# Moving half of the early modulation rows from TensorE to VectorE inside a state-space scan

## The chip, the cores and the metric

The kernel runs on one core of a Trainium2 chip, in one launch, all in fp32 or in fp32 split in two parts. The metric is device time in microseconds of that core; the kernel before took 3451.58 us, the median of three runs (3449.02 to 3452.08).

## The reference

Two transformer blocks on 256 tokens of width 2048. The change touches the beginning of the first block and one small product that belongs to the second. Cut to what matters:

```python
xn = rmsnorm(h, norm1_g)                      # 256 x 2048
z  = xn @ w_in                                # q, k, v, o, gates, u
# S5: 64 groups of 16 channels, 64 complex states each
xr, xi = u @ bbr, u @ bbi                     # inputs of the scan
s[t] = a * s[t-1] + x[t]                      # complex, a constant in t
y  = Re(s) @ c_re - Im(s) @ c_im + d * u
...
mod = silu(c) @ w_ada + b_ada                 # 2048 -> 6 * 2048, one row, second block
```

The kernel sees `mod` as 24 rows of 512 numbers. Each row is a sum over 2048 values of silu(c), so each needs 4 MB of `w_ada`. The first 12 rows are computed during the scan, the others much later.

## The kernel before

The whole of it is one function, `build`, with closures for each engine, synchronised by hand with semaphores; every engine runs its own list in program order.

**Slabs.** Weights arrive as slabs of 512 rows by 512 columns (1 MB). SyncE (SP) issues them in the fixed order of the list `front` (L209) and waits before each until the slab that held its slot has been used (`slot_free`, L305). Ring slots are four, six in the scan (L245).

**Before the scan.** TensorE turns x, multiplies the eight slabs of u (`u_slabs`, L713), and turns parameters and u. VectorE computes the parameters, biases the gates (L998) and copies u out of PSUM (L1003, four copies, which the scan's first inputs wait for). GpSimd builds small tables (L655 to L668) and then `tables(c)` (L563): six instructions of 128x1024 that make the rotation table of a chunk; two tables are kept, so `tables(c)` for c of 2 or more waits for the states of chunk c-2 (`s_st`, L676).

**The scan, eight chunks.** For chunk c TensorE runs `projection(3c)`, `outputs(c-1)`, `projection(3c+1)`, `inputs(c+1)`, `projection(3c+2)`. A projection is one slab of q, k or v (`whole_slab`, L363) followed by two slabs of `w_ada` (`modulate_slab`, L459, with 32 columns of `spread` as the weights, accumulated in PSUM bank 5). VectorE, per chunk (L1023 to L1048): eight products with one input in PSUM and one in SBUF (L1030, L1031), which release the next `inputs`; two sums (L1034, L1035), eight scans (L1039) and four products (L1043 to L1046), all with two inputs in SBUF, the last of which releases `outputs(c)` and the table after next; then `take_outputs(c-1)` (L1018, one input in PSUM). At the end VectorE copies bank 5 out (L1051), and a barrier of all engines follows.

The later rows of `mod` are already summed by VectorE in the second block.

Of the kernel before, what the change touches and what calls it, by code (L numbers as in the profile page):

```python
# [15 lines left out]
P = 128  # L16
NB = 512
# [12 lines left out]
def build(nc, a, out):  # L30
    T, D = a["x"].shape[1:]
    TT = T // P
    KD = D // P
# [4 lines left out]
    DH = W // H  # L38
# [31 lines left out]
    with ctx:  # L70
# [126 lines left out]
        ROWS = NMOD * OB  # L197
        IN_BLOCKS = 4 * W // NB
        ROWS_S5 = 12
        FIRST_LATER = ROWS_S5  # L200
        FIRST_FFN = ROWS - OB
        ROWS_MIX = FIRST_FFN - FIRST_LATER
        ADA_BEFORE = [x * 4 * ROWS_S5 // (3 * SC) for x in range(3 * SC + 1)]

        def ada_slabs(lo, hi):
            return [("ada", n // 4, n % 4) for n in range(lo, hi)]

        front = [("in", C_U + b * NB, j) for b in range(2) for j in range(4)]
        for x in range(3 * SC):  # L209
# [33 lines left out]
            first_slab.append(first_slab[-1] + s.n)  # L243

        WIDE, S0 = SLOTS + 2, place_of["in", 0, 0]  # L245
        WIDE_END = S0 + (4 * (ROWS_S5 + IN_BLOCKS - 2)) // (2 * WIDE) * 2 * WIDE
        more_slots = []

        QUERY_EXTRA = {4: WIDE, 5: WIDE + 1, 6: WIDE + 2, 7: WIDE + 3, 12: WIDE, 13: WIDE + 1}
# [265 lines left out]
        row = place.take(24, P)  # L515
        cw_at = place.at
        cw_row = place.take(P)
        assert place.at <= kept_at
        u_nat = view(pool[:, turned_at:turned_at + TT * SC * P], [TT, SC * P])
        over_x = Places(res_)  # L520
        scanned, out_re = over_x.take(2, TC, T), over_x.take(2, TC, T)
# [57 lines left out]
                                         sem("s5_outputs_taken"))  # L579
        s_proj, s_v5 = sem("qkv_taken"), sem("s5_vector_step")  # L580
        O0 = place_of["in", (IN_BLOCKS - 2) * NB, 0]
        with nc.Block() as block:
            @block.sync
            def _(sp):
                x_tiles = a["x"][0].rearrange("(t p) d -> t p d", p=P)
                R = row[0:TILES]
                sp.dma_start(gain_lines, a["norm1_g"][0].rearrange("(k p) -> k p", p=P)).then_inc(s_rows, 16)
                sp.dma_start(res[:, 0, :], x_tiles[0]).then_inc(s_xt[0], 16)
                sp.dma_start(res[:, 1, :], x_tiles[1]).then_inc(s_xt[1], 16)
                sp.dma_start(R[:, 0, :], a["s5_lambda_re"][0].rearrange("(j g) p -> j (g p)", g=2)).then_inc(s_par, 16)  # L590
                sp.dma_start(R[:, 1, :], a["s5_lambda_im"][0].rearrange("(j g) p -> j (g p)", g=2)).then_inc(s_par, 16)
                sp.dma_start(R[:, 23, 0:2], a["s5_log_dt"][0].rearrange("(j g) -> j g", g=2)).then_inc(s_par, 16)
                for m in range(SLOTS):
                    issue(sp, FRONT, m, m)
                for i, n in enumerate(("s5_c_re", "s5_c_im")):
                    sp.dma_start(c_nat[i], a[n][0].rearrange("g h p -> (g h) p").rearrange("(c q) p -> q c p", q=P))\
                      .then_inc(s_cl_, 16)
                sp.dma_start(c_row, a["c_2"][0].rearrange("(k p) -> p k", p=P), allow_slow_non_contiguous=True)\
                  .then_inc(s_cl, 16)
                sp.wait_ge(s_wz, 1)  # L600
                sp.dma_start(wg[:, :, 0:2 * H], w_in[:, C_GATES:C_U].rearrange("(k p) n -> p k n", p=P)).then_inc(s_wg, 16)
                for i, n in enumerate(("s5_b_re", "s5_b_im")):
                    sp.dma_start(b_raw[i], a[n][0].rearrange("(j g) p h -> (g p) j h", g=2)).then_inc(s_bl, 16)
                sp.dma_start(gate_b, a["b_gates"][0].partition_broadcast(P)).then_inc(s_late, 16)
                sp.dma_start(glu_nat, a["s5_glu_w"][0].rearrange("g h k -> (g h) k").rearrange("(c q) k -> q c k", q=P))\
                  .then_inc(s_late, 16)
                sp.dma_start(d_col, a["s5_d"][0].rearrange("g h -> (g h)").rearrange("(c q) -> q c", q=P),
                             allow_slow_non_contiguous=True).then_inc(s_late, 16)
                sp.dma_start(cw_row[0:CW * QC, :], a["conv_qk_w"][0].rearrange("i (c p) -> (i c) p", p=P))\
                  .then_inc(s_late, 16)  # L610
                stream_on(sp, U0, U0 + 8)
                sp.wait_ge(s_late, 64)
                sp.wait_ge(s_prt, 1)
                stream_on(sp, S0, O0)

            @block.gpsimd
            def _(g):
                def constants():
# [3 lines left out]
                    def then(ins):  # L622
# [3 lines left out]
                    g.memset(stat[:, 8:10], 1.0).then_inc(s_one, 1)  # L626
                    g.memset(wg, 0.0).then_inc(s_wz, 1)
                    g.memset(spread, 0.0).then_inc(s_sz, 1)
                    g.memset(ident[:, :], 0.0)
                    g.memset(ones[:, :], 1.0)  # L630
                    g.memset(upto[:, :], 1.0)
                    g.memset(maskG, 1.0)
                    g.memset(maskB, 1.0)
                    then(g.memset(causal[:, :], 0.0))
                    g.affine_select(out=ident[:, :], in_=ident[:, :], compare_op=ALU.not_equal, fill=1.0, base=0,
                                    pattern=[[-1, P]], channel_multiplier=1)
                    g.affine_select(out=upto[:, :], in_=upto[:, :], compare_op=ALU.is_ge, fill=0.0, base=0,
# [33 lines left out]
                def other_tables():  # L671

                    g.wait_ge(s_bm, 1)
                    for c in range(1, SC):
                        if c >= 2:
                            g.wait_ge(s_st, c - 1)  # L676
                        tables(g, c)

                constants()
# [4 lines left out]
            def _(pe):  # L684
# [74 lines left out]
                def s5():  # L759
# [12 lines left out]
                    def outputs(c):  # L772
# [9 lines left out]
                                                        start=n == 0, stop=n == len(terms) - 1)  # L782
                        last.then_inc(s_yp, 1)

                    def projection(x):

                        b, j = divmod(x, 4)
                        if j == 0 and b:
                            pe.wait_ge(s_proj, 2 * b)
                        whole_slab(pe, place_of["in", b * NB, j], [(ps[6 + t][:, :], t) for t in range(TT)], 4 * j,  # L790
                                   j == 0, j == 3)
                        for n in range(ADA_BEFORE[x], ADA_BEFORE[x + 1]):
                            r, j = divmod(n, 4)
                            modulate_slab(pe, place_of["ada", r, j], r, j, 5, n == 0, n == ADA_BEFORE[-1] - 1)

                    pe.wait_ge(s_cbc, 8)
                    pe.wait_ge(s_cs, 1)
# [19 lines left out]
            def _(act):  # L817
# [50 lines left out]
                def s5():  # L868

                    for b in range(IN_BLOCKS - 2):  # L870
                        act.wait_ge(slabs_used, place_of["in", b * NB, 3] + 1)
                        for t in range(TT):
                            if b < 4:
                                dst, src = nat[:, t, b * NB:(b + 1) * NB], ps[6 + t][:, :]
# [11 lines left out]
            def _(dve):  # L886
                def norm1():
# [20 lines left out]
                    then(nc.vector.tensor_scalar(stat[:, 2:2 + TT], stat[:, 0:TT], 1.0 / D, EPS, ALU.mult, ALU.add))  # L908
                    dve.wait_ge(s_rt, 1)
                    then(nc.vector.reciprocal(stat[:, 6:6 + TT], stat[:, 4:4 + TT]))  # L910

                def parameters():

# [83 lines left out]
                    for t in range(TT):  # L997
                        last = v.scalar_tensor_tensor(zg[:, t, :], ps[5][:, T + t * 8:T + t * 8 + 2 * H], rms[t], gate_b,  # L998
                                                      ALU.mult, ALU.add)
                    last.then_inc(s_zg, 1)  # L1000
                    for n in range(4):
                        dve.wait_ge(s_upe, n + 1)
                        v.tensor_copy(uT[:, 2 * n:2 * n + 2, :].rearrange("p k t -> p (k t)"), ps[n][:, :]).then_inc(s_uc, 1)  # L1003

                def s5():
# [12 lines left out]
                        v.scalar_tensor_tensor(uT[:, c, :], uT[:, c, :], d_col[:, c:c + 1], ps[4][:, 0:T],  # L1018
                                               ALU.mult, ALU.add).then_inc(s_yd, 1)

                    then(v.memset(v_aug[:, :, :, DH:DH + 1], 1.0))
                    for c in range(SC):
                        tab = tables_[c % 2]  # L1023
                        dve.wait_ge(s_xp, c + 1)
# [21 lines left out]
                        v.tensor_tensor(out_im[:, 1], scanned[:, 1], tab[:, 0], ALU.mult).then_inc(s_st, 1)  # L1046
                        if c:
                            take_outputs(c - 1)  # L1048
                    take_outputs(SC - 1)
                    dve.wait_ge(slabs_used, place_of["ada", FIRST_LATER - 1, 3] + 1)  # L1050
                    v.tensor_copy(mod_acc, ps[5][:, :])  # L1051
# [2672 lines left out]
```

## Time and profile before

| | |
|---|---|
| median of three runs | 3451.58 us |
| the profiled execution | 3452.86 us, span 3451.1 us |
| TensorE, VectorE, GpSimd busy over the span | 76%, 71%, 31% |
| mean granted TensorE clock | 0.874 of full speed |
| the scan (first projection to last `w_ada` slab) | 75.45 to 311.94 us |

Times in the rows below are us from the start of the span. A timeline row gives start, duration, engine, line, operation, output and inputs, and how many instructions are merged; in brackets the idle time before and what ended it. Durations of instructions that overlap in the pipeline reach into their successor, so the pace is read from start to start. A window row gives the window and its length, then busy time and instruction count of TensorE (PE), its weight loads, VectorE (DVE), ScalarE (ACT) and GpSimd (POOL), the granted TensorE clock as a share of full speed, the mean busy share of the DMA engines and GB/s. The row of a source line gives count, shortest, median and longest duration in ns, first and last start, and the form.

### The profile page before, as it was taken

To read this page: it belongs to the slowest core of one execution; us is meant where nothing else is said; L and a number is where in the kernel's file an instruction comes from. 1 tells how busy PE (TensorE), PEld (TensorE's weight loads), DVE (VectorE), ACT (ScalarE), POOL (GpSimd) and SP (SyncE) were. 2 spreads that over 40 slices of the span, in tenths; PEclk is the share of its full clock that TensorE was granted. 3 is DMA by queue.
4 is the path that set the end of the run, shared out by engine and by line. 5 is a ranking of instruction groups with operands and counts; after the bars stand their busy time and mean duration, and the time that the engine had idled before them with its cause. 6 is when DMAs were issued, how large, how long until landed. Compare 5 with 4: busy or idle time off the path is not lost. (4 is left out here: it accounts for less than half of the span.)

```text
span 3451.1 us, 27040 instructions
## 1 busy us (share of the span) xinstructions
PE 2616.9 (76%) x10347; PEld 1780.9 (52%) x10347; DVE 2466.5 (71%) x2533; ACT 828.5 (24%) x794; POOL 1077.7 (31%) x652
## 2 busy tenths in 40 slices
PE   9999999624160700025558999999999999999999
PEld 4344574201020200002225888788788788888887
DVE  3865648889999999987776877689666544444565
ACT  2002231100000100000003333365434433333333
POOL 6440007577868688876561000000000000000000
PEclk9999999867575855557778999999999999999999
DMA  7996459999999999999997998454666555555775
GB/s 220 321 322 232 170 184 394 410 422 422 422 420 421 399 422 422 422 422 422 422 422 267 327 320 282 141 165 158 205 204 249 171 190 189 188 190 187 265 268 186
DMA packets 329842, 1023.36 MB, mean 297 GB/s; under 512 B 33528, under 2 KB 34056, under 8 KB 263052
## 3 DMA queue, kind: packets, MB, share of 16 engines
q1 hardware_dynamic: 255836, 484.97, 41.3%
q0 software_dynamic: 73904, 537.04, 37.5%
q8 instruction: 63, 1.03, 0.1%
q14 instruction: 39, 0.32, 0.0%
HBM read 1015.08 MB, written 6.86 MB: 296 GB/s over the span
## 5 line engine op out<-in xcount | busy, mean ns | idle before, releaser
L401 DVE TENSOR_TENSOR slab_low<-ring,slab_high 128x2048 fp32r<-128x2048 f32 x220 | 504.3, 2292 | 489.1 <-ACT slab_high L394 489.0
L394 ACT CAST slab_high<-ring 128x2048 fp32r<-128x2048 f32 x284 | 542.3, 1910 | 893.0 <-PE bank L380 722.8
L1915 POOL DMA_INDIRECT pool<-in_peer_u,pool x239 | 493.3, 2064 | 303.9 <-DVE pool L1641 202.0
L1691 DVE CUSTOM_DVE_ANT_0 pool<-pool,nat 128x2048 f32<-128x2048 f32 x235 | 535.1, 2291 | 44.0 <-DMA pool<-in_peer_u,pool 42.1
L378 PE MATMUL bank<-slab_high,left_high 128*128 128x512 f32 x1408 | 551.8, 392 | 9.4 <-DVE res L1729 4.0
L380 PE MATMUL bank<-slab_high,left_low 128*128 128x512 f32 x1408 | 549.6, 390 | 0.0
L379 PE MATMUL bank<-slab_low,left_high 128*128 128x512 f32 x1408 | 549.3, 390 | 0.0
L2426 PE MATMUL bank<-pool,causal 128*128 128x512 f32 x288 | 182.8, 794 | 415.1 <-ACT causal L2106 324.0
L1702 DVE SCALAR_TENSOR_TENSOR res<-pool,res 128x2048 f32<-128x2048 f32 x169 | 397.4, 2351 | 104.6 <-DMA pool<-in_peer_v,pool 90.8
L1915 POOL DMA_INDIRECT pool<-in_peer_v,pool x241 | 389.1, 1614 | 217.7 <-PE bank L2426 113.2
L2426 PEld LDWEIGHTS bank<-pool,causal 128*128 128x128 f32 x288 | 71.2, 258 | 527.2 <-issue 353.9
L2426 PE MATMUL bank<-pool,upto 128*128 128x512 f32 x288 | 192.8, 832 | 196.6 <-DMA pool<-in_peer_v,pool 110.3
L378 PEld LDWEIGHTS bank<-slab_high,left_high 128*128 128x128 f32 x1408 | 265.4, 188 | 68.5 <-DVE res L1729 4.9
L380 PEld LDWEIGHTS bank<-slab_high,left_low 128*128 128x128 f32 x1408 | 265.2, 188 | 55.3
L379 PEld LDWEIGHTS bank<-slab_low,left_high 128*128 128x128 f32 x1408 | 265.4, 188 | 54.7
L369 PE MATMUL bank<-ring,left_scratch 128*128 128x512 f32 x640 | 283.3, 596 | 0.4 <-DMA ring<-in_w_in 0.4
L2426 PEld LDWEIGHTS bank<-pool,upto 128*128 128x128 f32 x288 | 74.3, 270 | 314.7 <-issue 224.9
L401 DVE TENSOR_TENSOR ring_low<-ring,slab_high 128x2048 fp32r<-128x2048 f32 x64 | 146.4, 2292 | 82.3 <-ACT slab_high L394 81.3
L369 PEld LDWEIGHTS bank<-ring,left_scratch 128*128 128x128 f32 x640 | 119.1, 190 | 148.6 <-issue 147.4
L2547 PE MATMUL bank<-slab_high,left_high 128*128 128x512 f32 x384 | 153.0, 398 | 7.6 <-ACT slab_low_scratch L2521 3.5
L2549 PE MATMUL bank<-slab_high,left_low 128*128 128x512 f32 x384 | 150.1, 391 | 0.0
L2548 PE MATMUL bank<-ring_low,left_high 128*128 128x512 f32 x384 | 150.1, 391 | 0.0
(619 smaller groups left out, 3188.4 us busy)
## 6 DMA issues: line engine op xcount, KB each, us to landing
ring<-in_w_in SPq DMA_DIRECT2D x148, 1024.0 KB, 5.1
ring<-in_w_ffn_in SPq DMA_DIRECT2D x88, 1024.0 KB, 5.0
ring<-in_w_ffn_out SPq DMA_DIRECT2D x44, 1024.0 KB, 5.1
ring<-in_w_out SPq DMA_DIRECT2D x32, 1024.0 KB, 5.1
nat<-in_w_ada SPq DMA_DIRECT2D x64, 512.0 KB, 5.6
ring<-in_w_ada SPq DMA_DIRECT2D x24, 1024.0 KB, 8.3
pool<-in_w_ada SPq DMA_DIRECT2D x24, 1024.0 KB, 8.6
left_scratch<-in_w_ada SPq DMA_DIRECT2D x32, 512.0 KB, 5.7
```

Of the source, the lines that this page charges most:

```text
L369: last = nc.tensor.matmul(o, raw_left[:, k0 + k, t * P:(t + 1) * P], slot(g)[:, k, :], start=start and k == 0, stop=stop and k == KS - 1)
L378: nc.tensor.matmul(o, lh, high[:, part, k, :], start=first, stop=False)
L379: nc.tensor.matmul(o, lh, low[:, part, k, :], start=False, stop=False)
L380: last = nc.tensor.matmul(o, ll, high[:, part, k, :], start=False, stop=final)
L394: nc.scalar.copy(high[:, n % PARTS], ring[:, g % SLOTS]).then_inc(high_done, 1)
L401: eng.tensor_tensor(dst, ring[:, g % SLOTS], high[:, n % PARTS].bitcast(F32), ALU.subtract)\
L1691: v.tensor_tensor_reduce(out=row, in0=row, in1=nat[:, t, :], scale=1.0, scalar=0.0, op0=ALU.mult, op1=ALU.add, accum_out=actv[:, t, m:m + ...
L1702: v.scalar_tensor_tensor(res[:, t, :], home(q, m), actv[:, t, m:m + 1], res[:, t, :], ALU.mult, ALU.add).then_inc(s_free, 1)
L1915: g.indirect_dma_start(dst, None, a[table][0], bass.IndirectOffsetOnAxis(idx[:, t, n:n + 1], 0))\
L2426: last = nc.tensor.matmul(ps[k][:, :], diagonals[sums_done(q, n) % 2], home(q, n)[:, k * NB:(k + 1) * NB], start=n == pe_rows[t][0], stop= ...
L2547: nc.tensor.matmul(o, lh, hi, start=first, stop=False)
L2548: nc.tensor.matmul(o, lh, ring_low[:, g % SLOTS, k, :], start=False, stop=False)
```

## The change

Six of the twelve early rows leave TensorE. Their 24 MB come as 48 pieces of 128 rows by 1024 columns (512 KB, two mod rows at once). VectorE multiplies each piece by one column of silu(c) and adds it to a running sum (one instruction of 128x1024 per piece), and TensorE folds each of three sums over the partitions with two matmuls. Each projection is left with one `w_ada` slab. SP issues 16 pieces before the scan and 5 per chunk in the scan (2 in the seventh, none in the eighth); VectorE takes the first 16 between the gates' bias and the copies of u, the others after `take_outputs`. A piece is issued when the piece before it in the same place has been added. GpSimd's `tables(c)` waits for `inputs(c-1)` as well. ScalarE waits for pieces in two places, and a memset moves.

```diff
+        ROWS_DVE = 6
+        ROWS_PE = ROWS_S5 - ROWS_DVE
-        ADA_BEFORE = [x * 4 * ROWS_S5 // (3 * SC) for x in range(3 * SC + 1)]
+        ADA_BEFORE = [x * 4 * ROWS_PE // (3 * SC) for x in range(3 * SC + 1)]
...
+        homes_scan = left_homes + [v_flat[:, 2 * NB:4 * NB]]
+        PIECES, AT_ONCE = ROWS_DVE // 2 * KD, KD
+        PER_CHUNK = (5, 5, 5, 5, 5, 5, 2, 0)
+        piece_home = [h % 8 if h < AT_ONCE else (0, 1, 6, 7, 8)[(h - AT_ONCE) % 5] for h in range(PIECES)]
+        before_piece = [max([x for x in range(h) if piece_home[x] == piece_home[h]], default=-1) for h in range(PIECES)]
+        chunk_pieces = [AT_ONCE + sum(PER_CHUNK[:c]) for c in range(SC + 1)]
+        FOLD_AT = {3: 0, 13: 1, 22: 2}
...
             def _(sp):
-                stream_on(sp, U0, U0 + 8)
+                def piece(h):
+                    pair, k = divmod(h, KD)
+                    if before_piece[h] >= 0:
+                        sp.wait_ge(s_pd, before_piece[h] + 1)
+                    sp.dma_start(home_at[piece_home[h]], w_ada[k * P:(k + 1) * P, pair * 2 * NB:(pair + 1) * 2 * NB])\
+                      .then_inc(piece_landed(h)[0], 16)
+                sp.wait_ge(s_step, 1)
+                for h in range(6):
+                    piece(h)
+                stream_on(sp, U0, U0 + 4)
+                sp.wait_ge(s_bm, 1)
+                piece(6)
+                sp.wait_ge(s_gpe, 1)
+                sp.wait_ge(s_cs, 1)
+                piece(7)
+                for n in range(4, 8):
+                    stream_on(sp, U0 + n, U0 + n + 1)
+                    for h in range(8 + 2 * (n - 4), 10 + 2 * (n - 4)):
+                        piece(h)
-                stream_on(sp, S0, O0)
+                for c in range(SC):
+                    ahead = S0 + max(c - 1, 0) * per_chunk
+                    stream_on(sp, ahead, ahead + per_chunk if c else ahead)
+                    for h in range(chunk_pieces[c], chunk_pieces[c + 1]):
+                        piece(h)
+                stream_on(sp, S0 + (SC - 1) * per_chunk, O0)
...
             def _(g):
+                    g.memset(one_column, 0.0)
+                    g.memset(one_column[:, 31:32], 1.0)
...
                         if c >= 2:
                             g.wait_ge(s_st, c - 1)
+                            g.wait_ge(s_xp, c)
                         tables(g, c)
...
+                    def fold_pair(pair):
+                        pe.wait_ge(s_pd, KD * (pair + 1))
+                        for i in range(2):
+                            r = 2 * pair + i
+                            last = nc.tensor.matmul(ps[5][32 * i:32 * i + 32, :], one_column[:, 31 - r:63 - r],
+                                                    pair_sums[pair % 2][:, i * NB:(i + 1) * NB], start=False, stop=False)
+                        last.then_inc(s_fold, 1)
...
+                        if b == 0:
+                            act.wait_ge(s_pd, AT_ONCE)
+                        if b == 4:
+                            act.wait_ge(s_pd, chunk_pieces[SC - 2])
...
+                def pieces(lo, hi):
+                    for h in range(lo, hi):
+                        pair, k = divmod(h, KD)
+                        part, c, into = home_at[piece_home[h]], spread[:, k, 31:32], pair_sums[pair % 2]
+                        dve.wait_ge(*piece_landed(h))
+                        if k == 0:
+                            if pair >= 2:
+                                dve.wait_ge(s_fold, pair - 1)
+                            ins = nc.vector.tensor_scalar(into, part, c, None, ALU.mult)
+                        else:
+                            dve.wait_ge(s_pd, h)
+                            ins = nc.vector.scalar_tensor_tensor(into, part, c, into, ALU.mult, ALU.add)
+                        ins.then_inc(s_pd, 1)
...
                     last.then_inc(s_zg, 1)
+                    dve.wait_ge(s_cs, 1)
+                    pieces(0, AT_ONCE)
...
-                    then(v.memset(v_aug[:, :, :, DH:DH + 1], 1.0))
...
+                        if c == SC - 2:
+                            dve.wait_ge(s_fold, 2)
+                            v.memset(v_aug[:, :, :, DH:DH + 1], 1.0)
+                        pieces(chunk_pieces[c], chunk_pieces[c + 1])
                     take_outputs(SC - 1)
```

## Rows read from the trace of the kernel before

**Rows 1.** Windows: engines, clock and DMA before the scan and in it.

```profile
12.00:75.45 63.45, 63.40 (x218) 31.04 (x218) 27.35 (x78) 13.54 (x26) 38.15 (x60) 1.00 0.68 189
75.45:311.94 236.49, 236.49 (x1154) 95.07 (x1152) 159.00 (x188) 7.60 (x12) 87.55 (x41) 1.00 0.89 318
```

**Rows 2.** Timeline of TensorE: last u slabs, then one chunk of the scan.

```profile
43.53 13.98 PE L369 MATMUL bank<-ring,left_scratch 128*128 128x512 f32 x32
...
174.09 7.13 PE L369 MATMUL bank<-ring,left_scratch 128*128 128x512 f32 x16
181.15 1.92 PE L464 MATMUL bank<-ring,pool 128*32 128x512 f32 x16
183.00 1.15 PE L768 MATMUL bank<-pool 32*128 32x256 f32 x16
184.08 7.13 PE L369 MATMUL bank<-ring,left_scratch 128*128 128x512 f32 x16
...
201.80 1.05 PE L781 MATMUL bank<-res,pool 128*32 128x256 f32 x16
...
203.64 7.13 PE L369 MATMUL bank<-ring,left_scratch 128*128 128x512 f32 x16
```

**Rows 3.** Timeline of VectorE: copies of u, first chunk, last instruction before the barrier.

```profile
74.34 2.48 DVE L1003 COPY pool<-bank 128x512 f32<-128x512 f32 x4 [30.27 <-PE bank L755]
...
85.60 0.69 DVE L1030 TENSOR_TENSOR pool<-bank,pool 128x512 f32<-128x512 f32 x1 [8.76 <-issue]
...
90.51 1.23 DVE L1034 TENSOR_TENSOR pool<-pool,res 128x1024 f32<-128x1024 f32 x1
...
98.85 1.22 DVE L1044 SCALAR_TENSOR_TENSOR res<-res,pool 128x1024 f32<-128x1024 f32 x1
...
312.02 0.69 DVE L1051 COPY pool<-bank 128x512 f32<-128x512 f32 x1 [8.44 <-PE bank L464]
```

**Rows 4.** Timeline of VectorE: second chunk, end of the rotation to the outputs taken.

```profile
106.67 0.68 DVE L1031 TENSOR_TENSOR res<-bank,parts_scratch 128x512 f32<-128x512 f32 x1
107.39 1.88 DVE L1034 TENSOR_TENSOR pool<-pool,res 128x1024 f32<-128x1024 f32 x1
109.19 2.94 DVE L1035 TENSOR_TENSOR pool<-pool,res 128x1024 f32<-128x1024 f32 x1
112.17 8.93 DVE L1039 TENSOR_TENSOR_SCAN res<-pool 128x256 f32<-128x256 f32 x8
...
125.69 0.47 DVE L1018 SCALAR_TENSOR_TENSOR pool<-pool,bank 128x256 f32<-128x256 f32 x1
```

**Rows 5.** One source line: the eight scans of the second chunk.

```profile
L1039 DVE TENSOR_TENSOR_SCAN res<-pool x8: 657/658/2767, 112.2 to 120.4; 128x256 f32<-128x256 f32 x8
```

**Rows 6.** Timeline of GpSimd: the second table and part of the third.

```profile
72.82 1.93 POOL L569 TENSOR_TENSOR parts_scratch<-parts_scratch 128x1024 f32<-128x1024 f32 x1
...
82.78 2.36 POOL L574 TENSOR_TENSOR parts_scratch<-parts_scratch 128x1024 f32<-128x1024 f32 x1
102.49 1.93 POOL L569 TENSOR_TENSOR pool<-parts_scratch 128x1024 f32<-128x1024 f32 x1 [17.35 <-DVE parts_scratch L1046]
...
108.14 2.91 POOL L572 TENSOR_TENSOR parts_scratch<-parts_scratch 128x1024 f32<-128x1024 f32 x1
111.13 3.24 POOL L573 TENSOR_TENSOR pool<-pool,parts_scratch 128x1024 f32<-128x1024 f32 x1
```

**Rows 7.** Timeline of SP: issues of slabs before the scan.

```profile
31.57 19.47 SPq L311 DMA_DIRECT2D ring<-in_w_in  x5
...
72.15 0.37 SPq L311 DMA_DIRECT2D ring<-in_w_in  x1
```

**Rows 8.** Window in which slabs 4 to 7 land.

```profile
36.00:38.00 2.00, 2.00 (x6) 0.94 (x5) 1.90 (x4) 0.00 (x0) 1.96 (x4) 1.00 1.05 406
```

**Rows 9.** Timeline of TensorE, second half: equal groups after waits of different length.

```profile
666.21 3.67 PE L2426 MATMUL bank<-parts_scratch,upto 128*128 128x512 f32 x8 [2.30 <-DMA parts_scratch<-in_peer_v,pool]
673.65 6.22 PE L2426 MATMUL bank<-parts_scratch,causal 128*128 128x512 f32 x8 [3.77 <-DMA parts_scratch<-in_peer_v,pool]
```

More of the change, by code:

```diff
@@ L202, in build @@
         ROWS_MIX = FIRST_FFN - FIRST_LATER
-        ADA_BEFORE = [x * 4 * ROWS_S5 // (3 * SC) for x in range(3 * SC + 1)]
+        ADA_BEFORE = [x * 4 * ROWS_PE // (3 * SC) for x in range(3 * SC + 1)]
         def ada_slabs(lo, hi):
-            return [("ada", n // 4, n % 4) for n in range(lo, hi)]
+            return [("ada", ROWS_DVE + n // 4, n % 4) for n in range(lo, hi)]
         front = [("in", C_U + b * NB, j) for b in range(2) for j in range(4)]
@@ L517, in build, with piece_landed @@
         cw_row = place.take(P)
+        one_column = place.take(64)
         assert place.at <= kept_at
+        v_flat = v_aug.rearrange("p t h d -> p (t h d)")
+        left_homes = [aTs[:, KD * T + i * 2 * NB:KD * T + (i + 1) * 2 * NB] for i in (2, 3, 0, 1)]
+        nat_homes = [nat_[:, i * 2 * NB:(i + 1) * 2 * NB] for i in range(4)]
+        homes_first = left_homes[0:2] + nat_homes + left_homes[2:4]
+        homes_scan = left_homes + [v_flat[:, 2 * NB:4 * NB]]
+        PIECES, AT_ONCE = ROWS_DVE // 2 * KD, KD
+        PER_CHUNK = (5, 5, 5, 5, 5, 5, 2, 0)
+        piece_home = [h % 8 if h < AT_ONCE else (0, 1, 6, 7, 8)[(h - AT_ONCE) % 5] for h in range(PIECES)]
+        home_at = homes_first + homes_scan[4:]
+        before_piece = [max([x for x in range(h) if piece_home[x] == piece_home[h]], default=-1) for h in range(PIECES)]
+        chunk_pieces = [AT_ONCE + sum(PER_CHUNK[:c]) for c in range(SC + 1)]
+        pair_sums = [row[:, 16:24, :].rearrange("p r q -> p (r q)"), v_flat[:, 0:2 * NB]]
+        s_pl = [sem(f"modulation_piece_landed{i}") for i in range(len(home_at))]
+        s_pd, s_fold = sem("modulation_pieces_added"), sem("modulation_pairs_folded")
+        FOLD_AT = {3: 0, 13: 1, 22: 2}
+        assert chunk_pieces[-1] == PIECES and len(FOLD_AT) == ROWS_DVE // 2 and row.shape[1] == 24
+        def piece_landed(h):
+            return s_pl[piece_home[h]], 16 * sum(piece_home[x] == piece_home[h] for x in range(h + 1))
         u_nat = view(pool[:, turned_at:turned_at + TT * SC * P], [TT, SC * P])
@@ L793, in projection @@
                             r, j = divmod(n, 4)
-                            modulate_slab(pe, place_of["ada", r, j], r, j, 5, n == 0, n == ADA_BEFORE[-1] - 1)
+                            if x in FOLD_AT and n == ADA_BEFORE[x]:
+                                fold_pair(FOLD_AT[x])
+                            modulate_slab(pe, place_of["ada", ROWS_DVE + r, j], ROWS_DVE + r, j, 5, n == 0,
+                                          n == ADA_BEFORE[-1] - 1)
                     pe.wait_ge(s_cbc, 8)
```

3 lines of the change are left out of this document (2 added, 1 removed).

## The prediction, made before the changed kernel had run

> **What bounds the kernel now.** I read the windows first. In the scan TensorE is busy for 236.49 of 236.49 us at full clock, VectorE for 159.0, GpSimd for 87.6, and the DMA engines for 0.89 of their time; before the scan TensorE is full as well, while the DMA moves only 189 GB/s [rows 1]. So up to 311.94 us TensorE alone sets the end, and there is room to load ahead of the scan. The timeline of TensorE gives the prices there: a projection steps by 7.06 us (174.09 to 181.15), its two `w_ada` slabs by 1.85 (181.15 to 183.00), `inputs` by 1.08, `outputs` by 1.84, a chunk by 29.55 (174.09 to 203.64) [rows 2]. The timeline of VectorE then shows what it has left. Undisturbed, a chunk takes it 16.9 us: the rotation 4.9 (85.60 to 90.51), the rest 12.0, until the states are out and the third table starts at 102.49 [rows 3, 6].
>
> The second chunk is the row that matters. GpSimd makes a table beside it. The rotation, with one input in PSUM, keeps its pace (0.68). The instructions with two inputs in SBUF do not: the second sum takes 2.94 instead of 1.2, one scan 2.77 instead of 0.66, and the eight scans 8.93 [rows 4, 5]. GpSimd's products stretch too, from 1.93 to 2.91 [rows 6]. The starts fit an exchange one by one: a GpSimd instruction, then a VectorE one, and so on (sum ends about 109.3, GpSimd's L572 runs to 111.05, the next sum to 112.13, L573 to 114.37). From rotation start at 102.47 to the start of L1018 at 125.69 it is 23.2 us instead of 16.9, so one table costs 6.3 even when 4.9 of rotation cover its beginning.
>
> **The change, part by part.**
>
> TensorE. 24 slabs go, one per projection, 0.93 each (half of 1.85): -22.2. Three folds of two small matmuls come; no row has them, the nearest is one slab of four, so 0.9 each (0 to 1.9): +2.8. If TensorE stayed the bound, this would be the result, about -19.
>
> DMA bytes are the same 24 MB; 8 MB move ahead of the scan. Six pieces (3.1 MB) are issued at 31.57, ahead of slabs 4 to 7 [rows 7]. At the 406 GB/s of that stretch [rows 8] they take 7.8 us; starting about 33.5 and with slab 4's 2.6 behind them, slab 4 lands near 44.3, and TensorE wants it at 43.53 [rows 2]: +0.8 (0 to 2.5). The Trainium skill's page "SBUF — State Buffer" (Summary: rules for kernel authors) says to reckon with about 358 GB/s from HBM. By that the stall would be 2.1 us instead of 0.8; the trace's 406 is above it and stands.
>
> The first 16 additions. Pieces 14 and 15 are issued behind slab 11, which waits for TensorE to use slab 7 (72.15 before [rows 7], now some 73). Their 2.1 MB take 5.2 us at the same rate after 1.5 to 2 of start-up, so piece 15 lands about 80. GpSimd is making tables then, so each of the two additions waits for one of its instructions: piece 15 is added near 85. The four copies of u (2.48 [rows 3]) are queued behind it on VectorE, `inputs(0)` behind those, and the rotation of chunk 0 starts about 89 (86 to 91) instead of 85.60.
>
> GpSimd. Its tables are pushed on by the same exchange, about 1 for each of 15 two-input additions (2.91 less 1.93 [rows 6]): the second table runs from about 87 to beyond 100 instead of 72.8 to 85.1. So chunk 0, undisturbed before, now meets it. The rotation covers two to three instructions, the other three cost some 6 us.
>
> The additions in the scan. One costs 1.2 alone, the price of L1044, the same operation on the same shape, with a constant where the addition has a column as its scalar [rows 3]. VectorE reaches the five right after the states and `take_outputs` (0.47 [rows 4]); the end of those states is what releases `tables(c+2)`. Both engines start together. If an addition exchanges as the sum of [rows 4] did, it takes its own 1.1 and a GpSimd instruction of 1.9 to 2.35: about 3.0, so five take 15 instead of 6. No row shows this operation beside GpSimd; the bounds are 1.2 alone and 3.3 (1.1, and the 2.2 that the long scan of 2.77 waited). I take 3.0, since the nearest rows, a sum and a scan with two inputs in SBUF, both wait. The rotation that follows covers the sixth GpSimd instruction. A chunk then takes 16.9 + 0.4 + 15 = 32.2 us of VectorE, against 29.55 now. The Trainium skill's page "SBUF — State Buffer" (Who interferes with whom) makes it a rule: any VectorE instruction with two SBUF inputs blocks with a GpSimd one that reads SBUF, for the whole instruction. The trace agrees for sums and scans (2.94 and 2.77); for the addition no run here shows it, and by this rule the second rival would fall away.
>
> The new wait on `s_xp`. `tables(c)` now also waits for `inputs(c-1)`. Those follow the rotation of chunk c-2, 12 us ahead of its states, so the wait does not bind while VectorE is late; cost 0. If TensorE were the late one, it would move the table off the additions onto rotation and sums (first rival). Nothing is queued behind it on GpSimd but tables.
>
> SP. Slabs 18 and on are queued behind pieces that wait for VectorE's additions. The first lands some 6 us after the last addition of a chunk, about when TensorE wants it. A late one costs nothing as long as TensorE waits for rotations anyway (about 5 us per chunk); its outputs have some 15 us of slack against VectorE.
>
> Waits of ScalarE: 0. TensorE reaches the slabs before them later than VectorE the pieces, since the fifth column block stands behind `inputs(7)`, which needs rotation 6; were they late, the next block's projection would wait for its banks. The moved memset and GpSimd's two at the start: 0. They lie beside TensorE's scan and under the landing of x; without that cover each is a fraction of a microsecond.
>
> **The sum**, along VectorE: rotation 0 at 89; chunk 0: 16.9 + 6 + about 12 (five additions, the first one free of waiting) = 35, to 124; chunks 1, 2, 4, 5 at 32.2: 252.8; chunk 3, whose first addition is a one-input product, 29: 281.8; chunk 6 with two additions and no table left, 16.9 + 0.4 + 2.5 = 19.8: 301.6; chunk 7 16.7: 318.3. Then `take_outputs` 0.4, outputs 1.84, the last projection 7.06, one slab 0.93, the copy 0.69 [rows 3]: 329 instead of 312.71, +16. All that follows the barrier moves with it. The profiled execution took 3452.86, 1.3 above the median of the runs; 3452.9 + 16 - 1.3 gives 3467.
>
> One thing on top. TensorE now waits. After a wait of 3.77 us a group took 6.22 instead of 3.67, after 2.30 it did not [rows 9]. That costs nothing inside the scan, where TensorE has slack, and 0 to 2.6 at the last outputs.
>
> Bounds: 25 to 27 additions beside tables at 2.8 to 3.3 make -5 to +8; the start -3 to +2; the clock 0 to +2.6. So +8 to about +28.
>
> **The rivals.**
>
> First, the new wait does its work: TensorE is late enough for tables to start with the rotation. Then a chunk costs 16.9 + 0.4 + 6.3 for additions + 6.3 for the table = 29.9; the sum comes to about 321, +9, 3460. For it: in the later chunks of before, VectorE waited for TensorE. Against: rotation 0 already starts late, and each such chunk still exceeds TensorE's 26.8 (29.55 less 3 times 0.93).
>
> Second, the one on the other side: additions do not exchange with GpSimd, and five take 6.3 us. VectorE needs 23.6 per chunk and TensorE 26.8, so TensorE stays the bound: 0.8 - 22.2 + 2.8 = -18.6, 3433. It decides where the mean of VectorE's first six chunks falls below 29.4, the length at which the sum equals 312.7. For it: no row shows this instruction beside GpSimd. Against: all others with two SBUF inputs wait.
>
> Third, slabs behind waiting pieces come later than I reckon, or TensorE's clock falls each chunk so that it becomes the bound: 2 to 3 us more in each of six chunks on top of the forecast, +30 or more, 3482.
>
> **How the numbers follow.** Forecast 0.66, first rival 0.12, second 0.17, third 0.05. The range takes the forecast's bounds and most of the first rival: 3454 to 3479; the second and the third are left out. A measurement of this kernel can tell about 0.2%, 6.9 us. Faster: the second rival and a sliver, 0.18. Same: about half of the first and the forecast's low end, 0.13. Slower: the rest, 0.69.
>
> **What would show it.** Right: additions during a table at a mean near 3 us, 1.2 without one; tables starting at the end of states; TensorE waiting for VectorE's rotation some 5 us per chunk; VectorE's chunk near 32; the barrier near 328. Wrong: additions of 1.2 to 1.3 us beside GpSimd, TensorE without gaps and the barrier near 294; or a changed time behind the barrier, which I take as constant.

## The result and the profile after

The changed kernel takes 3470.6 us (median of 5 runs, 3468.22 to 3471.7) against 3451.58 (5 runs, 3449.02 to 3453.72) for the kernel before: ratio 1.0052, interval 1.0041 to 1.0062. It is slower by about 19 us. The profiled execution took 3471.7 with a span of 3470.0; before, the span was 3451.1.

The barrier divides the loss. The copy that ends in front of it ran until 312.71 before [rows 3] and until 330.06 + 0.69 = 330.75 now: +18.04. From there to the end of the span it was 3451.1 - 312.71 = 3138.39 and is 3470.0 - 330.75 = 3139.25: +0.86. So nearly all of it happened in the scan. The windows of the changed kernel, with the columns of [rows 1] (start and end, length, then busy time of PE, PEld, DVE, ACT and POOL, granted clock, DMA share, GB/s), for the scan (from 0.69 us behind the start of the first projection at 76.49), the last `outputs`, the first transposes behind the barrier, and a longer stretch there:

```profile
77.18:330.06 252.88, 229.25 (x971) 93.71 (x970) 234.35 (x225) 7.36 (x12) 126.57 (x46) 0.95 0.76 271
318.36:321.50 3.14, 3.14 (x32) 1.58 (x32) 0.00 (x0) 0.00 (x0) 0.00 (x0) 0.58 0.43 168
...
332.05:335.10 3.05, 3.05 (x17) 3.05 (x17) 2.69 (x5) 3.01 (x5) 0.00 (x0) 0.57 0.57 177
...
331.80:345.00 13.20, 13.13 (x56) 8.98 (x57) 10.64 (x26) 9.69 (x14) 0.15 (x1) 0.87 0.23 63
```

VectorE's busy time went from 159.00 to 234.35 us, GpSimd's from 87.55 to 126.57. TensorE lost work and is idle for 252.88 - 229.25 = 23.6 us; it was never idle before [rows 1]. The DMA is below its rate of before. Busy time alone does not say what sets the end; the timelines do. VectorE's, with the first rotation of each of the first four chunks at L1114 and the additions at L992 (the product that begins a sum is L989); the columns are start, length, engine, line, operation, tile, count and the wait ahead:

```profile
83.69 2.47 DVE L1088 COPY pool<-bank 128x512 f32<-128x512 f32 x4
...
88.38 0.69 DVE L1114 TENSOR_TENSOR pool<-bank,pool 128x512 f32<-128x512 f32 x1 [2.22 <-POOL pool L597]
...
111.53 0.75 DVE L989 TENSOR_SCALAR pool<-left_scratch,pool 128x1024 f32<-128x1024 f32 x1
...
123.66 0.68 DVE L1114 TENSOR_TENSOR pool<-bank,parts_scratch 128x512 f32<-128x512 f32 x1
...
155.32 0.68 DVE L1114 TENSOR_TENSOR pool<-bank,pool 128x512 f32<-128x512 f32 x1
...
160.22 1.23 DVE L1118 TENSOR_TENSOR pool<-pool,res 128x1024 f32<-128x1024 f32 x1
...
171.96 0.47 DVE L1103 SCALAR_TENSOR_TENSOR pool<-pool,bank 128x256 f32<-128x256 f32 x1
172.35 11.43 DVE L992 SCALAR_TENSOR_TENSOR pool<-left_scratch,pool 128x1024 f32<-128x1024 f32 x4
183.89 3.18 DVE L992 SCALAR_TENSOR_TENSOR pool<-pool 128x1024 f32<-128x1024 f32 x1
186.99 0.68 DVE L1114 TENSOR_TENSOR pool<-bank,parts_scratch 128x512 f32<-128x512 f32 x1
...
204.02 2.83 DVE L992 SCALAR_TENSOR_TENSOR pool<-left_scratch,pool 128x1024 f32<-128x1024 f32 x1
206.77 2.41 DVE L989 TENSOR_SCALAR pool<-left_scratch,pool 128x1024 f32<-128x1024 f32 x1
...
317.74 0.47 DVE L1103 SCALAR_TENSOR_TENSOR pool<-pool,bank 128x256 f32<-128x256 f32 x1
330.06 0.69 DVE L1139 COPY pool<-bank 128x512 f32<-128x512 f32 x1 [7.95 <-PE bank L466]
```

From rotation to rotation it is 35.28 us for chunk 0 (88.38 to 123.66), 31.66 for chunk 1 and 31.67 for chunk 2 (155.32 to 186.99). From 88.38 to the end of the row at 317.74 VectorE has no idle time: each instruction begins as the one before ends. Where the 31.67 go is seen in chunk 2: 16.6 us from 155.32 to 171.96, 0.4 for the outputs, and 14.6 from 172.35 to 186.99 for five additions, 2.9 each. GpSimd beside them, with the end of its first table and the start of its third ahead:

```profile
85.93 2.34 POOL L597 TENSOR_TENSOR pool<-pool,parts_scratch 128x1024 f32<-128x1024 f32 x1
...
111.75 2.32 POOL L592 TENSOR_TENSOR pool<-parts_scratch 128x1024 f32<-128x1024 f32 x1 [8.84 <-issue]
...
172.18 1.93 POOL L592 TENSOR_TENSOR pool<-parts_scratch 128x1024 f32<-128x1024 f32 x1 [14.55 <-DVE parts_scratch L1130]
174.06 2.91 POOL L593 TENSOR_TENSOR parts_scratch<-parts_scratch 128x1024 f32<-128x1024 f32 x1
176.93 2.90 POOL L594 TENSOR_TENSOR pool<-parts_scratch 128x1024 f32<-128x1024 f32 x1
...
185.94 3.36 POOL L597 TENSOR_TENSOR pool<-pool,parts_scratch 128x1024 f32<-128x1024 f32 x1
```

The table starts with VectorE's additions, when the last states are out (L1130). The five additions end at 187.07, while its sixth instruction runs; that one goes on to 189.30, under the next rotation. Each step of one engine is a step of the other: 2.87 us from 174.06 to 176.93. The one-line view gives lowest, median and highest ns of one instruction, the first and last start and the shape:

```profile
L992 DVE SCALAR_TENSOR_TENSOR pool<-left_scratch,pool x22: 2759/2764/2830, 112.4 to 275.5; 128x1024 f32<-128x1024 f32 x22
L992 DVE SCALAR_TENSOR_TENSOR pool<-pool x6: 2759/3180/3181, 121.0 to 278.4; 128x1024 f32<-128x1024 f32 x6
...
L989 DVE TENSOR_SCALAR pool<-left_scratch,pool x3: 746/801/2406, 44.7 to 206.8; 128x1024 f32<-128x1024 f32 x3
```

TensorE now is the engine that waits. Its row in the view of waits (total, times, longest) from 70 to 330 us, for the rotation:

```profile
PE bank L820 <- DVE res L1115: 16.2, 6, 5.3
```

and its timeline in chunks 0 and 1 and at the end of the scan (L820 is `inputs`, L833 `outputs`, L371 a projection, L466 a `w_ada` slab):

```profile
86.21 1.15 PE L820 MATMUL bank<-pool 32*128 32x256 f32 x16 [1.62 <-DVE pool L1088]
...
128.58 2.09 PE L820 MATMUL bank<-pool 32*128 32x256 f32 x16 [5.34 <-DVE res L1115]
130.60 9.06 PE L371 MATMUL bank<-pool,left_scratch 128*128 128x512 f32 x16
...
160.24 1.15 PE L820 MATMUL bank<-pool 32*128 32x256 f32 x16 [1.74 <-DVE res L1115]
162.10 8.66 PE L371 MATMUL bank<-pool,left_scratch 128*128 128x512 f32 x16 [0.71 <-DMA pool<-in_w_in]
...
318.36 1.53 PE L833 MATMUL bank<-res,pool 128*32 128x256 f32 x16 [4.07 <-DVE pool L1103]
319.59 2.00 PE L833 MATMUL bank<-parts_scratch,pool 128*32 128x256 f32 x16
321.52 7.48 PE L371 MATMUL bank<-pool,left_scratch 128*128 128x512 f32 x16
328.93 1.07 PE L466 MATMUL bank<-pool 128*32 128x512 f32 x8
```

A projection that took 7.13 [rows 2] takes 9.06 after a wait of 5.34. Inside the scan TensorE has the time to lose; at 318.36 it has not, and the slower `outputs` go into the result.

### The profile page after: what moved, and what is told of

Same layout as the page of the kernel before. It is cut to its first block and busy times, and to the rows that moved or that the text cites. A ratio compares the mean times of both kernels' runs of the same rounds, so it can differ in the third digit from the quotient of the medians.

```text
span 3470.0 us, 26804 instructions
## 1 busy us (share of the span) xinstructions
PE 2603.1 (75%) x10167; PEld 1779.6 (51%) x10167; DVE 2559.1 (74%) x2581; ACT 828.5 (24%) x794; POOL 1136.0 (33%) x654
## 5 line engine op out<-in xcount | busy, mean ns | idle before, releaser
L2003 POOL DMA_INDIRECT pool<-in_peer_v,pool x241 | 398.0, 1651 | 208.3 <-PE bank L2514 107.3
L2514 PE MATMUL bank<-pool,upto 128*128 128x512 f32 x288 | 182.4, 792 | 196.5 <-DMA pool<-in_peer_v,pool 111.9
L371 PE MATMUL bank<-ring,left_scratch 128*128 128x512 f32 x512 | 226.5, 596 | 0.6 <-ACT nat L947 0.4
L371 PEld LDWEIGHTS bank<-ring,left_scratch 128*128 128x128 f32 x512 | 95.7, 190 | 119.5 <-issue 117.8
```

The source lines that it names most:

```text
L371: last = nc.tensor.matmul(o, raw_left[:, k0 + k, t * P:(t + 1) * P], slot(g)[:, k, :], start=start and k == 0, stop=stop and k == KS - 1)
L2003: g.indirect_dma_start(dst, None, a[table][0], bass.IndirectOffsetOnAxis(idx[:, t, n:n + 1], 0))\
L2514: last = nc.tensor.matmul(ps[k][:, :], diagonals[sums_done(q, n) % 2], home(q, n)[:, k * NB:(k + 1) * NB], start=n == pe_rows[t][0], stop= ...
```

## The experiments

The theory: VectorE's chain sets the end of the scan, because each addition with both inputs in SBUF gives way to one GpSimd instruction. Against it stood that the new wait of the tables costs the time, that additions are simply dear, that late slabs or TensorE's clock set it, or that the late copies of u do. Times of before are the median of the runs beside each experiment: 3452.37 (the first four), 3451.14 (the next three), 3453.18 (the last two).

**No tables beside the additions.** Tables 2 to 7 are left out; one small memset stands for each, and the scan goes on with old values.

```diff
                         if c >= 2:
                             g.wait_ge(s_st, c - 1)
                             g.wait_ge(s_xp, c)
-                        tables(g, c)
+                            g.memset(tab_tmp[0][:, 0:1], 0.0).then_inc(s_tab, 1)
+                            g.wait_ge(s_tab, c + 1)
+                        else:
+                            tables(g, c)
```

> The changed kernel with GpSimd's tables 2 to 7 left out (a memset of one column signals in their place, so the rotations of chunks 2 to 7 use an old table). Theory (VectorE's additions lose time only because they exchange one by one with GpSimd's table instructions): from chunk 1 on every addition takes about 1.27 us, VectorE needs 16.9 + 0.4 + 6.3 = 23.6 per chunk, less than TensorE's 27, so TensorE is the bound again; the last copy before the barrier ends near 297 instead of 330.75 (before: 312.71) and the time is about 3437. Rival (the additions themselves, or the transfers of the pieces, are too slow whatever GpSimd does): the copy ends above 320 and the time stays above 3460.

Measured: 3440.95 us, ratio to before 0.9967 (0.9953 to 0.9981). VectorE's rows: the additions in the one-line view, and the copy ahead of the barrier in the timeline.

```profile
L995 DVE SCALAR_TENSOR_TENSOR pool<-left_scratch,pool x21: 1272/1284/1287, 134.8 to 260.0; 128x1024 f32<-128x1024 f32 x21
```

```profile
299.27 0.69 DVE L1142 COPY pool<-bank 128x512 f32<-128x512 f32 x1 [7.57 <-PE bank L466]
```

The same additions fall from 2.76 to 1.28 us and the barrier comes 30.8 us earlier than in the changed kernel (299.96 against 330.75). GpSimd's tables are what made them dear. The 3 us missing to the expected 297 match TensorE's wait of 2.9 for the copies of u, which stand behind the sixteenth addition on VectorE: once TensorE is the bound again, that wait counts.

**Additions cut to one column.** The 45 additions add one column of a piece instead of 1024, so the modulation rows are not computed; the instructions, waits, transfers and tables stay.

```diff
-                            ins = nc.vector.scalar_tensor_tensor(into, part, c, into, ALU.mult, ALU.add)
+                            ins = nc.vector.scalar_tensor_tensor(into[:, 0:1], part[:, 0:1], c, into[:, 0:1], ALU.mult, ALU.add)
```

> The changed kernel with the additions cut to one column (45 of 48; the three first products of a sum stay whole), so that the sums are left out; transfers, waits, folds and tables stay. Theory: GpSimd is no longer held up ahead of the scan and VectorE not in it, TensorE is the bound from the start; last copy before the barrier near 295, time about 3436. Rival (the order of transfers on SP or the folds cost the time): the copy ends above 310, time above 3450.

Measured: 3437.39 us, 0.9962 (0.9948 to 0.9976), the barrier's copy ending at 295.88. Without VectorE's work TensorE is the bound, and the saving of the slabs is real: 312.71 - 295.88 = 16.8 us. That is close to the -18.6 of the second rival. The rows of L992, in the one-line view and then one of them without a table beside it in the timeline, hold something that the expectation did not have:

```profile
L992 DVE SCALAR_TENSOR_TENSOR pool<-left_scratch,pool x22: 1692/1778/1781, 103.0 to 240.6; 128x1 f32<-128x1 f32 x22
```

```profile
261.72 0.21 DVE L992 SCALAR_TENSOR_TENSOR pool<-left_scratch,pool 128x1 f32<-128x1 f32 x1
```

An instruction on one column, 0.21 us alone, takes 1.78 beside a table. The loss is 1.57 us for one column and 1.48 for 1024 (2.76 against 1.28): it goes with the GpSimd instruction, however little VectorE has to do.

**One input in SBUF.** From the 17th piece on, the additions become sums over a piece's own columns: as many columns read from the piece, one input. The last two running sums are thereby left out.

```diff
-                            ins = nc.vector.scalar_tensor_tensor(into, part, c, into, ALU.mult, ALU.add)
+                            if h < AT_ONCE:
+                                ins = nc.vector.scalar_tensor_tensor(into, part, c, into, ALU.mult, ALU.add)
+                            else:
+                                ins = nc.vector.tensor_reduce(into[:, 0:1], part, AX, ALU.add)
```

> The changed kernel with the additions of the scan (pieces 16 and on) replaced by a sum along each row of the piece, an instruction that reads as much but has one input in SBUF instead of two; the running sums are left out. Tables stay. Theory (the second SBUF input is what makes an addition wait for GpSimd): these take about 1.2 us each also while a table is made, no GpSimd instruction is stretched by them, a chunk of VectorE falls to about 24 and TensorE is the bound; last copy near 297, time about 3437. Rival (any VectorE instruction on SBUF of this length exchanges with GpSimd): they take near 3 us as the additions did, the copy ends near 330, time about 3470.

Measured: 3442.27 us, 0.9972 (0.996 to 0.9983); the copy ends at 300.73. VectorE in the one-line view, and GpSimd in the timeline at the same time:

```profile
L995 DVE TENSOR_REDUCE pool<-left_scratch x24: 1202/1220/1221, 111.5 to 262.1; 128x1 f32<-128x1024 f32 x24
```

```profile
161.50 1.94 POOL L593 TENSOR_TENSOR parts_scratch<-parts_scratch 128x1024 f32<-128x1024 f32 x1
```

Beside a full table the reduction keeps 1.22 us and GpSimd keeps 1.94. So neither a busy GpSimd nor 1024 columns read is enough. The reduction also writes only one column, but so did the additions cut to one column, and they waited: for this addition the second input in SBUF makes the difference. It is not the only way to wait, as the one-input product of chunk 3 shows below. The Trainium skill's page "SBUF — State Buffer" (Who interferes with whom) says that on trn2 `tensor_reduce` never contends, while an instruction with two SBUF inputs does with a GpSimd instruction that reads SBUF; this run (1.22) and the changed kernel (2.76) agree.

**Without the new wait.** The tables no longer wait for `inputs(c-1)`.

```diff
                             g.wait_ge(s_st, c - 1)
-                            g.wait_ge(s_xp, c)
                         tables(g, c)
```

> The changed kernel without GpSimd's new wait for the last chunk's inputs. Theory (the wait never binds, since the inputs it names are done some 12 us before the states that GpSimd waits for anyway): the same time as the changed kernel within 2 us, about 3470, last copy before the barrier within 0.5 us of 330.75. Rival (the wait puts tables late, or saves some contention): a difference of 5 us or more either way.

Measured: 3469.91 us, 1.005 (1.0033 to 1.0067), the copy ending at 330.54 against 330.75. The wait costs nothing here, and does nothing.

**Tables after the additions.** The tables wait for a chunk's last addition instead, which puts them beside rotation, sums and scans: the first rival, made to happen.

```diff
-                            g.wait_ge(s_xp, c)
+                            g.wait_ge(s_pd, chunk_pieces[c - 1])
```

> The changed kernel with GpSimd's new wait put on the additions of chunk c-2 instead of the inputs of chunk c-1, so that a table starts when the additions are done, together with the next rotation. Theory (a table costs VectorE only what the rotation does not cover): an addition of the scan takes 1.27 us, the rotation covers two and a half table instructions, the sums and the first scans lose about 6.3 us as in the second chunk of before; chunks 1 to 5 take 29.9 instead of 31.6, so the last copy before the barrier ends near 320 to 323 and the time is about 3461. Rival (the exchange costs one table per chunk wherever it starts): no change, 3470, copy near 330.

Measured: 3465.86 us, 1.0039 (1.0024 to 1.0055); the copy ends at 325.82, less of a gain than expected. VectorE:

```profile
141.04 5.44 DVE L992 SCALAR_TENSOR_TENSOR pool<-left_scratch,pool 128x1024 f32<-128x1024 f32 x4
...
152.69 2.13 DVE L1118 TENSOR_TENSOR pool<-pool,res 128x1024 f32<-128x1024 f32 x1
154.74 2.94 DVE L1119 TENSOR_TENSOR pool<-pool,res 128x1024 f32<-128x1024 f32 x1
```

Four additions now take 5.44 instead of 11.43, and the two sums behind the rotation 2.13 and 2.94 instead of 1.2 each; the eight scans behind them take 8.89 instead of 4.77. A chunk (L1118 to the next L1118, 152.69 to 183.24) is 30.55 instead of 31.67. The exchange was moved, not removed: rotation covers only the first instructions of a table, as it did before [rows 4, 6].

**Four rows instead of six.** VectorE takes four rows, TensorE eight: three pieces per chunk in place of five.

```diff
-        ROWS_DVE = 6
+        ROWS_DVE = 4
...
-        PER_CHUNK = (5, 5, 5, 5, 5, 5, 2, 0)
+        PER_CHUNK = (3, 3, 3, 3, 4, 0, 0, 0)
...
-        FOLD_AT = {3: 0, 13: 1, 22: 2}
+        FOLD_AT = {3: 0, 16: 1}
```

> Four rows instead of six on VectorE: 16 pieces ahead of the scan, then 3, 3, 3, 3, 4 in chunks 0 to 4, two folds. Theory: three additions beside a table cost 9 us, a chunk of VectorE takes 16.9 + 0.4 + 9 + about 1 = 27.3, under TensorE's 28 (29.55 less 16/8 slabs of 0.93 and 0.1 for the folds), so TensorE is the bound but for a short wait at the second inputs; it saves 16 slabs of 0.93 (14.9), less folds 1.0, less the stalls ahead of the scan 2.7 and 1.4 at the second inputs: last copy near 303, time about 3443, faster than before. Rival (any addition in the scan pays its exchange in full): each of 16 additions costs 1.9 us more, the copy ends above 312.

Measured: 3444.85 us, 0.9982 (0.9973 to 0.9991); the copy ends at 303.52. The additions are as dear as ever (2.76 beside a table), but three of them fit: VectorE's chunk of 27.1 us is now shorter than TensorE's 27.8, and TensorE waits only once in the scan, 1.6 us for the copies of u.

**Two rows, all ahead of the scan.** No addition is left in the scan at all.

```diff
-        ROWS_DVE = 6
+        ROWS_DVE = 2
...
-        PER_CHUNK = (5, 5, 5, 5, 5, 5, 2, 0)
+        PER_CHUNK = (0,) * SC
...
-        FOLD_AT = {3: 0, 13: 1, 22: 2}
+        FOLD_AT = {3: 0}
...
-                            dve.wait_ge(s_fold, 2)
+                            dve.wait_ge(s_fold, 1)
```

> Two rows on VectorE, all 16 pieces ahead of the scan, none in it, one fold. Theory: the part ahead of the scan costs what it did in the changed kernel (stalls of 1.0 and 1.6 us of TensorE, second table late), the scan gains 8 slabs of 0.93 less one fold of 0.5; last copy near 308, time about 3448. Rival (the part ahead is what made the change slow): copy above 313, time above 3453.

Measured: 3453.9 us, 1.0002 (0.9993 to 1.0012); the copy ends at 312.90. This expectation missed. TensorE at the start of the scan:

```profile
88.04 1.29 PE L820 MATMUL bank<-pool 32*128 32x256 f32 x16 [3.71 <-DVE pool L1088]
89.26 8.64 PE L371 MATMUL bank<-ring,left_scratch 128*128 128x512 f32 x16
```

With one slab less to do between the copies' last release and `inputs(0)`, and the copies still behind sixteen additions, TensorE waits 3.71 us, and the next two groups take 8.64 and 1.29 instead of 7.13 and 1.15. Eight slabs saved (0.85 each: a step of 1.0 for one slab left instead of 1.85 for two) are 6.8 us; the wait of 3.71, the slower groups (1.65), a later start of 0.78 and 0.85 for the fold (a slab with the fold and `outputs` steps by 3.57, without it by 2.72) take 7.0 back, which leaves the 0.19 measured. The rival's signs (above 313 and 3453) are all but met, so with two rows the part ahead of the scan eats what the slabs save. That it is not what made the changed kernel slow is shown by the next run.

**Copies of u ahead of the last four early additions**, with six rows and with four. The edit is the same in both; the second has the edit of four rows as well.

```diff
-                    pieces(0, AT_ONCE)
+                    pieces(0, 12)
                     for n in range(4):
                         dve.wait_ge(s_upe, n + 1)
                         v.tensor_copy(uT[:, 2 * n:2 * n + 2, :].rearrange("p k t -> p (k t)"), ps[n][:, :]).then_inc(s_uc, 1)
+                    pieces(12, AT_ONCE)
```

> The changed kernel with VectorE's four copies of u put ahead of the last four of the 16 early additions, so that TensorE no longer waits for them at the first inputs. Theory (in the changed kernel VectorE's chain sets the end, from the first rotation, which waits for GpSimd's first table): no change, last copy before the barrier within 1 us of 330.75, time about 3470. Rival (TensorE's wait at the first inputs is on the path): the copy ends 1.6 to 3 us earlier.

> Four rows on VectorE with the same move of the copies of u. Theory (with four rows TensorE sets the end, so its wait of 1.6 us at the first inputs, 3.7 in the two-row kernel, is on the path): the wait goes, part of it comes back at the second inputs, where VectorE is late; last copy near 302.5 instead of 303.5, time 3443 to 3444. Rival (all of it comes back there): 303.5, 3445.

Measured with six rows: 3470.81 us, 1.0054 (1.0038 to 1.0069), the copy ending at 330.71. TensorE's wait at the first inputs is gone and the end has not moved, so that wait was not what the changed kernel paid for: VectorE does the same work in another order. With four rows: 3442.58 us, 0.9971 (0.996 to 0.9982). The windows of the scan and the copy ahead of the barrier, with four rows:

```profile
77.00:302.00 225.00, 224.72 (x1036) 91.59 (x1034) 209.29 (x208) 7.69 (x13) 116.43 (x46) 1.00 0.81 292
```

```profile
302.13 0.69 DVE L1140 COPY pool<-bank 128x512 f32<-128x512 f32 x1 [8.44 <-PE bank L466]
```

TensorE is busy for 224.72 of 225.00 us at full clock, and the barrier's copy ends at 302.82, 9.9 us ahead of the kernel before and between the 302.5 of the theory and the 303.5 of the rival. This version is faster than both kernels, by about 11 us (3453.18 less 3442.58) and 28 us (3470.81, with the same work in the scan as the changed kernel, less 3442.58). Its lead over four rows without the move is 0.7 us at the barrier; their run times were not taken side by side.

## Why the prediction was right, and where it was not

**What sets the end: right.** VectorE's chain took TensorE's place. With VectorE's additions cut the scan ends at 295.88, with the tables cut at 299.96, with both at 330.75.

**The price of an addition beside a table: right, a little high.** 3.0 was taken from a sum and a scan; of the 28 beside tables, 23 took 2.76 to 2.83 and five, the last of chunks 1 to 5, 3.18, and five in a row 14.6 instead of 15. So chunks 1, 2, 4 and 5 took 31.66 to 31.68 where 32.2 was put: four times 0.5 to the good. The step of the second rival (additions that don't wait) fell; the runs without tables and with reductions show why.

**Rotation 0 at 89 and chunk 0 at 35: the numbers right (88.38 and 35.28), the way there in part luck.** The forecast put rotation 0 behind piece 15, the copies of u and `inputs(0)`. `inputs(0)` started at 86.21, and rotation 0 waited 2.22 us for the end of GpSimd's first table at 88.27. The run without the new wait had it the forecast's way: there `inputs(0)` started at 88.22 and released the rotation at 89.44. By that 1.22 us `inputs(0)` would have let the changed kernel's rotation start at about 87.4 (an estimate). Little hung on it: the additions behind the product of chunk 0 began at 112.27 in that run and at 112.38 in the changed kernel. TensorE's wait for slab 4 was 0.21 where 0.8 was put, though it reached the scan 1.04 later than before (76.49 for 75.45). By the 358 GB/s of the Trainium skill's page "SBUF — State Buffer" (Summary: rules for kernel authors) it would have been 2.1; the trace is below both.

**Chunk 3: wrong.** Its product, the second of its five instructions and not the first as the prediction has it, has one SBUF tile as input and was put as free of waiting, 29 us for the chunk; it took 31.13. In the timeline of VectorE above, the product at 206.77 takes 2.41 us beside a table, against 0.75 and 0.80 for the other two products in the one-line view of L989. Those two had GpSimd beside them as well: the one at 111.53 began 0.22 us ahead of the third table, whose first instruction then took 2.32 us instead of 1.93, and beside the one at 44.68 an instruction of GpSimd's small tables took 0.86 us instead of 0.41. So chunk 0's free product was free because it came first. The Trainium skill's page "SBUF — State Buffer" (Who interferes with whom) names `tensor_scalar` among the operations that can enter a two-port mode and then contend with GpSimd; the row at 206.77 agrees. A reduction, which has one input too, did not wait (1.22). Having one input was the wrong test. The miss of 2.1 cancels the 0.5 saved four times.

**Chunks 6 and 7: right** (19.63 and 16.64 for 19.8 and 16.7).

**The tail: at the upper part of its bounds.** From the `take_outputs` behind chunk 7's states at 317.74 to the copy's end it took 13.0 instead of 10.9. The two groups of `outputs` take 3.16 (318.36 to 321.52) where they took 1.84 [rows 2], and the last projection 7.41 instead of 7.06: 1.7, inside the 0 to 2.6 that were put for a wait ahead of them and taken as 0 in the sum. The windows above give a granted clock of 0.58 for the `outputs`, so most of that stretch, behind a wait of 4.07, ran at the lower of the clock's two levels, 1.2 and 2.4 GHz. The 0 of the sum was the term that was put too low.

**No change behind the barrier: nearly.** The first group of transposes there took 3.30 us, at a clock of 0.57 in the window, where it took 1.97 before: 1.3, which is more than the whole 0.86. But it hangs on little: the same group, after the same wait of 1.88, took 1.97 with the additions cut to one column and 3.61 in the fastest version, where TensorE had been busy throughout the scan. So TensorE's waits in the scan don't explain it. In the nine experiments the stretch from the barrier to the end lies between 3137.5 and 3139.8, and 0.86 is inside that spread. Why this group runs slow in one kernel and not in the next stays open.

**TensorE's waits of about 5 us per chunk: wrong in size.** They were 5.34, 1.74, 2.31, 1.05, 4.05 and 1.67, 16.2 in all. Most of the rest of the slack went into slower groups (9.06 and 9.14 after the long waits, for 7.13) and into slabs that landed 0.71 and 0.50 late. Slow groups came after shorter waits than the 3.77 of [rows 9], where 2.30 had cost nothing: a projection took 8.30 after 2.31, and 8.66 after 1.74 and 0.71 with `inputs` between. As VectorE sets the end, this costs nothing, as the prediction says of late slabs and of the clock inside the scan. The third rival, in which these set the end, falls with it: VectorE never waited for TensorE between rotation 0 and the `take_outputs` at 317.74.

**The new wait: right.** It costs 0 (3469.91 without it), and the first rival, in which it bound, is closed; forced by hand, that order gives 325.82 and not 321, since a chunk takes 30.55 and not 29.9.

In sum: the start -0.6, chunk 0 +0.3, four chunks -2.1, chunk 3 +2.1, chunks 6 and 7 -0.2, the tail +2.1 and the stretch behind the barrier +0.9, on a forecast of +16 (16.5 before rounding): +18.9, of which 18.04 lie ahead of the barrier's end.

## What to carry to other kernels

Before work is moved to an engine that has time left, look at which of its instructions will overlap those of an engine that makes them wait. On VectorE beside GpSimd an addition with both inputs in SBUF lost about 1.5 us at either size (2.76 for 1.28, 1.78 for 0.21), while the rotation's products with an input in PSUM (0.68 [rows 4]) and the reductions (1.22) lost nothing. That fewer and larger additions would lose less follows from this, but was not run. Then move only as much as keeps the receiving engine's chunk below the giving one's: six rows lost 19 us, four won 6, and 11 with the copies of u moved ahead. And where the bound engine waits for something, do not queue the moved work in front of it: with four rows, moving the copies ahead brought the barrier 0.7 us forward; with six, where VectorE set the end, it brought nothing.

## What the runs showed of the hardware

- Beside a GpSimd table, VectorE's addition of 128x1024 takes 2.76 us instead of 1.28, and one of 128x1 takes 1.78 instead of 0.21.
- A product with one SBUF tile and a column as its scalar (128x1024) took 2.41 us beside a table that was already running; where the product began first it took 0.75, and GpSimd's instruction 2.32 instead of 1.93. A reduction of the same tile took 1.22, and GpSimd's instruction beside it 1.94, its time alone.
- TensorE's groups were slower after waits of 5.34, 4.07, 4.05, 3.71 and 2.31 us (granted clock 0.50 behind the first and 0.58 behind the second, 0.82 to 0.86 behind 3.71 and 0.85 behind 2.31), and as fast as ever after 1.67 and 1.62. The wait alone does not decide: with six rows and the copies first, a projection took 8.83 us after a wait of 1.72 ahead of the `inputs` before it, and another 7.13 straight after one of 2.16. Behind the barrier the same group after the same 1.88 us took from 1.97 to 3.61 in different kernels.
